# Prompt attention and cached-sample attention of a decoder step in one interleaved stage

**Profiler page.** The page is one execution under the profiler, slowest core; times in us unless marked ns, Lnnn a source line. Parts: engine busy times, 40 slices in busy tenths (PEclk is TensorE's granted clock), DMA queues, the critical chain, the costliest instruction groups (busy, mean ns, idle before and its releaser), DMA issues. The chain is left out here.

```text
span 1986.9 us, 31801 instructions
## 1 busy us (share of the span) xinstructions
PE 1648.5 (83%) x11335; PEld 1106.1 (56%) x11335; DVE 884.4 (45%) x1295; ACT 574.2 (29%) x947; POOL 301.3 (15%) x392
## 2 busy tenths in 40 slices
PE   5999999698888698888867999997992699999910
PEld 3444445544444566565537999994442466677600
DVE  2010107454444344334344454543435466666638
ACT  1000003033444122222203343330001355555523
POOL 0000002000000311111102131311332111111044
PEclk8999999867887799999978999998996699999965
DMA  8423421000000799999945445445110799999954
GB/s 313 138 91 125 144 93 28 1 1 0 0 0 1 262 386 387 387 387 387 387 150 138 127 126 133 120 127 195 63 52 27 280 379 400 410 417 416 362 176 146
DMA packets 218792, 385.45 MB, mean 194 GB/s; under 512 B 18221, under 2 KB 110014, under 8 KB 210519
## 3 DMA queue, kind: packets, MB, share of 16 engines
q1 hardware_dynamic: 205560, 336.85, 47.7%
q0 software_dynamic: 8560, 30.97, 4.3%
q10 hardware_dynamic: 4608, 16.78, 2.1%
HBM read 354.48 MB, written 30.07 MB: 194 GB/s over the span
## 5 line engine op out<-in xcount | busy, mean ns | idle before, releaser
L326 PE MATMUL ps<-w_w,g_arena 128*128 128x512 f32 x512 | 228.1, 604 | 7.7 <-issue 4.1
L1503 PE MATMUL ps<-mix_x_hi,mix_w_hi 128*128 128x352 f32 x576 | 189.2, 328 | 19.4 <-DVE mix_x_lo L1467 16.9
L2185 DVE TENSOR_TENSOR ex_w_lo<-we_w_gu,ex_w_hi 128x1024 fp32r<-128x1024 f32 x128 | 150.8, 1221 | 106.5 <-ACT ex_w_hi L2230 105.8
L1503 PE MATMUL ps<-mix_x_hi,mix_w_lo 128*128 128x352 f32 x576 | 187.9, 326 | 0.0
L1503 PE MATMUL ps<-mix_x_lo,mix_w_hi 128*128 128x352 f32 x576 | 187.7, 326 | 0.0
L326 PEld LDWEIGHTS ps<-w_w,g_arena 128*128 128x128 f32 x512 | 97.5, 193 | 127.2 <-issue 125.9
L1133 PE MATMUL ps<-g_ident,sat_k_pg 128*128 128x128 f32 x1024 | 128.7, 280 | 41.7 <-DMA sat_k_pg<-cache_k 37.8
L2230 ACT CAST ex_w_hi<-we_w_gu 128x1024 fp32r<-128x1024 f32 x128 | 128.5, 1061 | 102.2 <-DMA we_w_gu<-w_exp_up 88.9
L1133 PEld LDWEIGHTS ps<-g_ident,sat_k_pg 128*128 128x128 f32 x1024 | 113.6, 143 | 74.5 <-issue 68.8
L1102 ACT COPY sat_kT<-ps 128x512 f32<-128x512 f32 x128 | 73.5, 587 | 248.6 <-PE ps L1133 248.6
L1545 DVE TENSOR_TENSOR mix_w_lo<-mix_w_raw,mix_w_hi 128x1024 fp32r<-128x1024 f32 x73 | 125.8, 1754 | 32.8 <-ACT mix_w_hi L1530 24.8
(11 more groups left out here) (377 smaller groups left out, 2416.0 us busy)
## 6 DMA issues: line engine op xcount, KB each, us to landing
sat_k_pg<-cache_k SPq DMA_DIRECT2D x256, 256.0 KB, 8.6
sat_v_pg<-cache_v SPq DMA_DIRECT2D x256, 256.0 KB, 8.6
we_w_gu<-w_exp_gate SPq DMA_DIRECT2D x32, 1024.0 KB
we_w_gu<-w_exp_up SPq DMA_DIRECT2D x32, 1024.0 KB
we_w_dn<-w_exp_down SPq DMA_DIRECT2D x32, 1024.0 KB, 8.5
mix_w_raw<-w_in SPq DMA_DIRECT2D x49, 512.0 KB
g_arena<-w_ada SPq DMA_DIRECT2D x16, 1024.0 KB
y_rows<-ex_y ACTq DMA_DIRECT2D x32, 512.0 KB, 8.3
```

The lines of the kernel that those rows point to most:

```text
L326: last = nc.tensor.matmul(ps[:, b, :], g.hT[:, k, t * P:(t + 1) * P], w[s][:, k, :], start=(k == 0), stop=(k == KD - 1))
L1503: last = nc.tensor.matmul(out, w[p][:, at], v[:, x, :], start=(i == 0 and k == 0), stop=(i == len(w_chunks) - 1 and k == 2))
L2185: nc.vector.tensor_tensor(w_lo[half][:, i], w_gu[s][:, i, half * KH:(half + 1) * KH, :], w_hi[half][:, i].bitcast(F32), ALU.subtract).then ...
```

**Starting point.**

- three runs, median (lowest to highest): 1983.03 us (1978.34 to 1990.95)
- profiled execution: its time, its span: 1988.9 us, 1986.9 us
- mean granted clock of TensorE: 0.896 of full speed
- busy: PE, DVE, ACT, POOL: 1648.5, 884.4, 574.2, 301.3 us
- moved by DMA: 385.45 MB, mean 194 GB/s

**Task.**

```python
def _fox_prompt(q, k, v, logf):                 # 1024 x 1024, 8 heads of 64, causal
    cum = jnp.cumsum(logf, axis=1)
    sc = q @ k.T * HEAD_DIM ** -0.5 + cum_q - cum_k
    ...
    return softmax(masked sc) @ v

def _fox_sample(q, k, v, logf, k_past, v_past, logf_past):   # 8 x 4 rows, 4096 keys
    suffix = lax.cumsum(lp, axis=1, reverse=True) - lp       # decay of each cached key
    cn = jnp.cumsum(logf, axis=1)
    s_past = q @ k_past.T * scale + cn + suffix
    s_new = q @ k.T * scale + cn_q - cn_k                    # causal among the 4
    p = softmax(concat(s_past, s_new))
    return p[past] @ v_past + p[new] @ v

def _layer(x, c, ...):
    h = x * (1.0 + sc1) + sh1
    q, k, v, logf, u, gv, ga, gg = _mixer_inputs(h, ...)     # h @ w_in
    a = fox_fn(q, k, v, logf)
    gm = gmlp_fn(u, gv)
    m = (sigmoid(ga) * (a @ w_ao) + sigmoid(gg) * (gm @ w_go)) @ w_o
    x = _layernorm(ALPHA * x + (1.0 + g1) * m, ln1_g, ln1_b)
    f = _moe(x * (1.0 + sc2) + sh2, ...)                     # top 2 of 16 experts
    x = _layernorm(ALPHA * x + (1.0 + g2) * f, ln2_g, ln2_b)
```

**Change tried.**

- `attend_prompt` and `attend_sample` become one function `attend`, fully unrolled over 70 steps. A step turns four pages of keys of the samples, scores the four pages of the step before, multiplies the values of four pages six steps back, and does one unit of prompt attention (128 query rows of one head). The prompt scores have one area of two PSUM banks in place of two such areas.
- The decay of every cached key is worked out once, ahead of the steps, into a table `decay` by 16 matmuls with a mask `suffix` and a correction by page; a step picks its rows by a matmul with a one-hot matrix of 128 columns.
- The prompt's value matmuls have 128 columns of queries each, where they had up to 512.
- q, k and v of the prompt, hT and uT are written to scratch in DRAM after the projections, and read back pair by pair in `attend` and block by block in `mix`.
- `combine` makes diagonal matrices of the expert weights on VectorE, TensorE sums the two gathered rows by them into PSUM, and VectorE multiplies by the gate; the steps of ScalarE and GpSimd for this are gone. The gathers have NY buffers.

```diff
-                    for j, at in quads:
-                        nc.tensor.matmul(ps[at, 4 + half, :], later_now[:, half, j, :], g.ones[:],
                                         start=True, stop=False, skip_group_check=True)
-                    for pp in range(4):
-                        for j, at in quads:
-                            nc.tensor.matmul(ps[at, 4 + half, 0:(pp + 1) * P], lf_now[:, half, 4 * j + pp, :],
-                                             g.after[:, (3 - pp) * P:4 * P], start=False, stop=False,
-                                             skip_group_check=True)
...
+                    for j, at in quads:
+                        nc.tensor.matmul(ps[at, 6, out], unit_row[:, u, :], decay[:, (4 * j + pp) * P + 1:(4 * j + pp + 1) * P + 1],
                                         start=True, stop=False, skip_group_check=True)
...
+                    for kb in range(i + 1):
+                        for hh in range(2):
+                            last = nc.tensor.matmul(ps[hh * HD:(hh + 1) * HD, b, 0:P], va[pair % 2][:, kb, hh * HD:(hh + 1) * HD],
+                                                    prT[hh][:, mm % 2, kb, :], start=(kb == 0), stop=(kb == i))
...
+                for n in range(S_STEPS + V_LAG):
+                    groups = qk_groups(n)
+                    if n < S_STEPS:
+                        key_columns(n, 0)
+                    if 0 <= n - DELAY < P_UNITS:
+                        prompt_scores(n - DELAY)
+                    for key in groups[:len(groups) // 2]:
+                        qk_columns(*key)
+                    if n < S_STEPS:
+                        key_columns(n, 1)
+                    for key in groups[len(groups) // 2:]:
+                        qk_columns(*key)
+                    if 0 <= n - DELAY - 1 < P_UNITS:
+                        prompt_turn(n - DELAY - 1)
+                    if 0 <= n - 1 < S_STEPS:
+                        sample_scores(n - 1)
+                    if n == DELAY - 2:
+                        new_scores()
+                    if n >= V_LAG:
+                        sample_values(n - V_LAG)
+                    if n >= 5 and (n - 5) % 4 == 0 and (n - 5) // 4 < S_UNITS:
+                        sample_turn((n - 5) // 4)
+                    mm = n - DELAY - 3
+                    if mm >= 0 and mm % 2 == 0 and mm // 2 < P_UNITS // 2:
+                        prompt_values(mm // 2)
...
+                def load_x(j):
+                    for q, src in ((0, g.hT_rows[:, j, 0:QC]), (1, g.hT_rows[:, j, QC:KD]), (3, g.uT_rows[:, j])):
+                        if j:
+                            sp.wait_ge(x_lo_done[q], j)
+                        sp.dma_start(x_raw[:, place[q]:place[q] + QC, :], src).then_inc(x_in[q], 16)
...
+                    for half in range(2):
+                        at = slice(half * 512, (half + 1) * 512)
+                        for i, src in enumerate((ya, yb)):
+                            last = nc.tensor.matmul(ps[0:rows, 2 * b + half, :], spread[0:rows, i, t, 0:rows],
+                                                    src[c][0:rows, at], start=(i == 0), stop=(i == 1))
+                    last.then_inc(summed[b], 1)
...
-                    nc.gpsimd.tensor_tensor(r_t[b][0:rows, :], r_t[b][0:rows, :],
-                                            g.rows["g2"][0 if t < PT else 1][0:rows, :], ALU.mult).then_inc(scaled[b], 1)
...
+                    nc.vector.tensor_tensor(r[0:rows, :], ps[0:rows, 2 * b:2 * b + 2, :].rearrange("p a n -> p (a n)"),
+                                            g.rows["g2"][0 if t < PT else 1][0:rows, :], ALU.mult).then_inc(gated[b], 1)
```

More of the change, by code:

```diff
@@ L896, in attend_sample, with row_tile, turn_groups, qk_groups @@
-def attend_sample(nc, io, g, ps):
+DELAY = 4
+V_LAG = 6
+ROW_TILES = (7, 0, 6, 1, 5, 2, 4, 3)
+PAIRS = H // 2
+PAIR_UNITS = 2 * PT
+P_UNITS = PAIRS * PAIR_UNITS
+S_UNITS = 2 * DEC_B
+S_STEPS = 4 * S_UNITS
+def row_tile(v):
+    return ROW_TILES[v % PAIR_UNITS // 2]
+def turn_groups(v):
+    i = row_tile(v)
+    return [(kb, min(4, i + 1 - kb)) for kb in range(0, i + 1, 4)]
+def qk_groups(n):
+    v = n - DELAY + 1
+    if v == 0:
+        return [(0, hh, which, half) for half in range(2) for hh in range(2) for which in range(2)]
+    pair, at = (v - 1) // PAIR_UNITS + 1, (v - 1) % PAIR_UNITS
+    if v < 0 or pair >= PAIRS or at < PAIR_UNITS - 2:
+        return []
+    return [(pair, hh, which, PAIR_UNITS - 1 - at) for hh in range(2) for which in range(2)]
@@ new lines, in bank_uses, with take @@
+def bank_uses():
+    uses = {}
+    def take(*key):
+        uses[key] = len(uses)
+    for n in range(S_STEPS + V_LAG):
+        for key in qk_groups(n):
+            take("qk", *key)
+        if 0 <= n - DELAY - 1 < P_UNITS:
+            for kb, _ in turn_groups(n - DELAY - 1):
+                take("p", n - DELAY - 1, kb)
+        if n >= 5 and (n - 5) % 4 == 0 and (n - 5) // 4 < S_UNITS:
+            take("turn", (n - 5) // 4)
+        m = n - DELAY - 3
+        if m >= 0 and m % 2 == 0 and m // 2 < P_UNITS // 2:
+            take("pv", m // 2)
+    return uses
@@ L986, in _, with load @@
                 sp.wait_ge(table_ready, 1)
-                def page_numbers(b, half, pp):
-                    return nc.values_load_multi_w_load_instructions(
-                        table[0:1, bass.ds((2 * b + half) * UP + 4 * pp, 8)], engines=(mybir.EngineType.SP,), min_val=0,
-                        max_val=n_pool - 1,
+                def load(dst, pool, arrived, step, pp):
+                    pages = nc.values_load_multi_w_load_instructions(
+                        table[0:1, bass.ds(4 * step, 4)], engines=(mybir.EngineType.SP,), min_val=0, max_val=n_pool - 1,
@@ L1020, in _, with keys, values, both @@
-                pipeline(sp, unit)
-                for first in (0, 2):
-                    values(DEC_B - 1, 1, first)
+                def keys(u, pp):
+                    sp.wait_ge(kT_full[1], START + 8 * u + 2 * pp - 6)
+                    load(k_pg, k_pool, k_in, 4 * u + pp, pp)
+                def values(u, pp):
+                    sp.wait_ge(pv_done, START + 4 * u + pp - 3)
+                    load(v_pg, v_pool, v_in, 4 * u + pp, pp)
+                def both(u):
+                    for pp in range(4):
+                        keys(u, pp)
+                        values(u - (2 if pp < 2 else 1), (pp + 2) % 4)
@@ new lines, in _ @@
+                for pp in range(4):
+                    if pp == 3:
+                        for b in range(4):
+                            sp.wait_ge(lfT_done[b], 1)
+                    load(k_pg, k_pool, k_in, pp, pp)
+                for pp in range(4):
+                    keys(1, pp)
+                    if pp >= 2:
+                        sp.wait_ge(in_page, 1)
+                        load(v_pg, v_pool, v_in, pp - 2, pp - 2)
+                for pp in range(4):
+                    keys(2, pp)
+                    if pp < 2:
+                        load(v_pg, v_pool, v_in, pp + 2, pp + 2)
+                    else:
+                        values(1, pp - 2)
@@ L1024, in _ @@
+                with sp.Fori(3, S_UNITS) as u:
+                    both(u)
+                for step in range(S_STEPS - V_LAG, S_STEPS):
+                    values(step // 4, step % 4)
             @block.gpsimd
@@ L1030, in _, with fetch @@
                         .then_inc(rows_in, 16)
+                def fetch(pair):
+                    if pair:
+                        pool.wait_ge(raw_used, 2 * pair)
+                    for which in range(2):
+                        pool.dma_start(raw[:, which], g.qkv_rows[which, pair]).then_inc(raw_in, 16)
+                    if pair >= 2:
+                        full(pool, "pv", PT * (pair - 2) + PT - 1)
+                    pool.dma_start(va[pair % 2][:], g.qkv_rows[2, pair]).then_inc(va_in[pair % 2], 16)
+                fetch(0)
                 pool.wait_ge(table_in, 16)
@@ L1041, in _, with stage @@
                                allow_small_or_imprecise_dtypes=True).then_inc(consts, 1)
+                def stage(pair):
+                    pool.wait_ge(raw_in, 32 * pair + 32)
+                    if pair:
+                        full(pool, "qk", pair - 1, 1, 1, 1)
+                        full(pool, "qk", pair - 1, 1, 0, 1)
+                        full(pool, "qk", pair - 1, 1, 1, 0)
+                        full(pool, "qk", pair - 1, 1, 0, 0)
+                    else:
+                        nc.gpsimd.memset(qa[:, :, :, HD:HD + 1], 1.0).then_inc(staged, 1)
+                        nc.gpsimd.memset(ka[:, :, :, HD + 1:HA], 1.0).then_inc(staged, 1)
+                    for which, (dst, scale) in enumerate(((qa, HD ** -0.5), (ka, 1.0))):
+                        nc.gpsimd.tensor_scalar(dst[:, :, :, 0:HD], raw[:, which].rearrange("p t (h d) -> p t h d", h=2),
+                                                scale, None, ALU.mult).then_inc(raw_used, 1)
```

(177 more changed lines are left out.)

1058 lines of the change are left out of this document (416 added, 642 removed).

**Outcome.** Faster: a run takes 8.8% less time than it did.

| | before | after |
|---|---|---|
| median (lowest to highest) | 1984.47 us (4 runs, 1978.34 to 1990.95) | 1812.09 us (4 runs, 1809.96 to 1813.05) |
| span of the profiled execution | 1986.9 us | 1807.8 us |
| mean granted clock | 0.896 | 0.944 |
| busy: PE, DVE, ACT, POOL | 1648.5, 884.4, 574.2, 301.3 us | 1580.4, 870.4, 566.9, 244.2 us |

The ratio is 0.9123, with a 95% interval of 0.9104 to 0.9141.

What follows compares the result with a forecast made beforehand. TensorE was taken to bound both merged attention stages, with DMA also binding the sample one before. From 1983 us, 100 for attention and 8 for the last stage came off, 15 for scratch was added: 1890 us, range 1830 to 1955.

Steps and rivals of the forecast that it cites:

- main mechanism: Merged attention: the cache has the whole stage to arrive in, DMA stops binding, TensorE limits; about 500 us.
- largest term: Attention, prompt and sample stages merged: from 646 us to about 545 us, 100 less.
- cost for the scratch: Stages' ends and block starts of the mix: writing and reading the scratch costs about 15 us.
- gain for the last stage: Last stage: losing the GpSimd multiply saves about 12 us, partly given back if TensorE's clock is low; 8 counted.
- The transfers: Sample attention: DMA at 1.03 stops binding once merged, as the cache has the whole stage to arrive in.
- The prompt's work: Prompt attention: TensorE's 217 us at clock 0.74 become about 161 us at full clock, 185 with smaller value matmuls.
- The step that failed: Merged attention steps: 445 us of TensorE work, about 500 us at a busy share near 0.9.
- value matmuls of 128 columns: Prompt attention: smaller value matmuls raise TensorE's full-clock work from about 161 to 185 us.
- The decays: Sample attention: 256 one-hot matmuls of 128 columns, 26 us, replace wide decays of about 63 us.
- Table and tail: Attention: the decay table ahead of the merged steps and the tail add some 40 to 45 us.
- The strongest way to the other side: Merged steps: three-engine chain idles TensorE, clock 0.74, 10.3 us a step, kernel about 2050; slower by over 1%: 0.07.

**Why the prediction fell short of the gain.**

The prediction said 1890 us, 1830 to 1955; the kernel takes 1812.09. The direction, the stage and the main mechanism were right. Its largest term, 100 us for attention, was 59 us too small, its cost for the scratch was some 10 us too large, and its gain for the last stage was 3.5 us too small by the medians.

- **Main cause of the outcome, and forecast as such: the two kinds of attention work fill each other's waits on TensorE.** With the changed kernel's steps taken apart and all the rest of the change kept, it took 2022.42 us in one run and 2047.0 us as the median of four on another chip, in place of 1812.09 us. In the traces, prompt part and sample part took 282.6 + 339.7 = 622.3 us apart, and 425.6 us interleaved: 196.7 us less. An estimate from their busy time and clock divides this. TensorE's idle time fell from 68.8 + 64.7 = 133.5 us to 22.7 us, which is 111 us. The prompt's 213.9 us of busy time at a granted clock of 0.76 would be 164 us at 0.99, which is 50 us. The remaining 36 us are what is left over. Overlap of different groups of matmuls explains some 20 of them: the rows of all groups sum to 471 us where TensorE was busy 403 us interleaved, and to 537 where it was busy 489 us apart. The last 16 us or so are not explained. The page "Perfetto Trace Analysis" of the Trainium skill, section "Optimization Strategy", says that interleaving regimes whose most-contended engine differs may improve a kernel; these measurements agree.
- **The transfers were forecast to stop binding, and TensorE to be the limit: borne out.** TensorE waited 37.8 us in the sample stage for pages of keys and waits for none in the interleaved steps, where the DMA share is 0.90. With 45.6 us of TensorE work added to those steps they became 40.2 us longer.
- **The prompt's work was forecast to run at full clock: borne out.** The prompt part's clock was 0.74 before and is 0.99 now, and the same score matmul of 512 columns takes 607 ns where it took 871; TensorE's two levels are 1.2 and 2.4 GHz, so at 0.74 of full speed it spent about half of the time at the lower one. Before, it waited again and again for ScalarE's copies and exponentials, at most 2.1 us at a time once the part had begun. With the steps apart and 504 matmuls added whose result nobody reads, on one chip, the clock of the prompt part went from 0.64 to 0.97, the part from 318.8 to 266.5 us, and the kernel from 2047.0 to 2003.1 us. Why the clock falls in this part is not shown further: the sample stage before had the same busy share of 0.88, at a clock of 0.99. The page "TensorE: Matmul & The Clock Gate" of the Trainium skill, section "What's actually happening", says that the default state is throttled and that activity releases the throttle. The run with the added matmuls agrees.
- **The step that failed: the merged steps were put at 500 us, 445 us of TensorE work at a busy share of 0.9.** They take 425.6 us: 402.9 us of work at a share of 0.947. Of the 74 us, the work makes about 47, the share 22, and rounding the rest. The work was too high because the busy times of two stages were added as if they took turns: apart, at full clock, they are an estimated 164 + 275 = 439 us, and interleaved 402.9. Two other terms were mis-sized, and that they nearly cancel is luck. For value matmuls of 128 columns, where there had been up to 512, 24 us were added without a row to show it; 576 of them show 39.4 us at a clock of 0.99. The wider ones showed 45.7 us, for each head of a pair at the same time, at 0.74, which would be 34 us at 0.99. So about 5 us were to be added. For the decays 37 us were taken off, and the busy time of the sample part fell by 22 us (296.9 to 275.0). Last, the share: the other kind of work fills more of the waits than was allowed for, and 22.7 us of idle time are left.
- **The decays, forecast to shrink from 63 to 26 us of work.** The wide ones sum to 63.2 us in their rows, but put back beside the one-hot ones they raised TensorE's busy time by 45.6 us and cost 40.2 us. So the change cannot save more than 40 us by them, and saves less by what the one-hot matmuls cost. With the steps apart it saves 22 us of busy time and no time at all: the sample part took 338.0 us with wide decays and 339.7 us with cheap ones, at a DMA share of 1.03 and 1.02.
- **Table and tail, forecast as 40 to 45 us: 71.9 us.** The table takes 30.2 us, in which TensorE waits 10.7 us for the samples' new rows and 7.8 us for the gathered forget values. The tail of 41.7 us holds the last prompt units and seven steps of values, which the prediction counted in the steps. This miss goes the other way and hides part of the one above.
- **The last stage, forecast at 8 us: 11.5 us by the medians.** With the stage of before put back the kernel took 1823.57 us. The stage itself takes 66.9 us where it took 82.2, before the change and when put back, 15.3 us less. VectorE's pass beside the GpSimd multiply took 2806 ns as a median and takes 1284 now, on nine tiles; its nine passes took 23.2 us before the change and take 11.5 us. From the first of these passes on, the stage became 17.5 us shorter (64.3 to 46.8 us), 11.7 of them by the pass. VectorE's waits for ScalarE's standard deviation, 7.0 us before, are gone too. Ahead of the first pass it became 2.2 us longer (17.9 to 20.1 us): TensorE works 5.7 us, at a clock of 0.66, before VectorE can take its first sum, where ScalarE took 1.2 us. So some of the gain is given back, as the prediction had it, but less than the 4 us it counted. The Trainium skill's page "SBUF — State Buffer", section "SBUF: two separate sides", describes a port pair that VectorE and GpSimd lock for a whole instruction and do not share, also when a VectorE instruction has two SBUF inputs and the GpSimd one reads SBUF; the two durations fit it.
- **The scratch, forecast to cost 15 us: 4.9 us at one place where it can be seen.** TensorE's gap ahead of the mix is 16.7 us and was 11.8, and the trace shows the three reads of the scratch issued there ahead of the first weights. The reads of the later blocks cost at most 0.4 us (the mix takes 291.1 us and took 290.7). The writes show no cost at the stages' ends: between the last write issued by the gate stage and the first instruction of attention lie 4.5 us, and 4.3 before. No run took the scratch out by itself.
- **The strongest way to the other side did not come about.** It had a chain across three engines leave TensorE idle and its clock at 0.74, at 10.3 us a step. A step takes 425.6 / 64 = 6.65 us. The chain is real: with the steps apart TensorE waited 61.8 us for ScalarE's exponentials, and in the interleaved steps for none of them.

**What to carry to other kernels.**

When two stages are bound by different things, one by a chain of engines and one by transfers, count both the idle time and the clock of TensorE that interleaving gives back: here an estimated 111 and 50 us of 197 us. Added work can cost less than nothing while TensorE's clock is down: 504 matmuls made a kernel 44 us faster here. A cheaper computation in a transfer-bound stage may save nothing until the stage has been freed from its transfers. Do not add the busy times of groups, or of two stages that are to be merged, as if they took turns: 63.2 us in the rows were 40.2 us in the time, and an estimated 439 us of work apart were 402.9 us together.

**What the runs showed of the hardware that was not expected.**

- Adding 504 matmuls of 128 columns to a part in which TensorE waits at most 2.9 us at a time made that part 52 us shorter (318.8 to 266.5 us), as the granted clock went from 0.64 to 0.97.
- The clock of a part with such gaps differed between two executions of the same instructions: 0.76 and 282.6 us in one, 0.64 and 318.8 us in the other. They were on two chips, so whether the chip or the execution makes the difference is open. On one chip the separated kernel's times spread over 20 us (2031.11 to 2051.28) and its mean clock from 0.886 to 0.902; those of the interleaved one spread over 3 us (1809.96 to 1813.05).
- Two parts with the same busy share of TensorE, 0.88, ran at granted clocks of 0.74 and 0.99.
